# Moving the last projection's early tiles from RWKV's score stages into its inversions, with compact blocks summed on VectorE and filling products on TensorE

## The chip, the cores and the metric

The kernel runs on one core of a Trainium2 chip. The metric is the device time of one execution in microseconds. TensorE (PE) multiplies, VectorE (DVE), ScalarE (ACT) and GpSimd (POOL) work on elements, SyncE (SP) issues nearly all the DMAs. TensorE's clock is granted at one of two levels, 1.2 or 2.4 GHz; the profile gives it as a share of 2.4 GHz (PEclk).

## What is computed

Two transformer-like blocks in f32 on 512 tokens of width 1024. The first has dilated attention and a gated delta rule. The second has three mixers over 512 tokens plus 256 of context (HGRN2, RWKV-7, neighbourhood attention), whose outputs are joined and projected:

```python
xl = xl + g1l * (jnp.concatenate([a_lat, b_lat, c_lat], axis=-1) @ w_out[layer])
h2l = (rms_norm(xl, norm2_gain[layer]) * (1.0 + sc2l) + sh2l).reshape(-1, D_MODEL)
xl = xl + g2l * hierarchical_moe(h2l, *moe_w).reshape(xl.shape)
```

Here `b_lat` is RWKV's part, a scan forward and one backward over the tokens:

```python
sa = jnp.einsum('bhvk,bhk->bhv', s, kk_t)
s = s * w_t[:, :, None, :] - sa[..., None] * ak_t[:, :, None, :] + v_t[..., None] * k_t[:, :, None, :]
```

The kernel computes each scan in 6 chunks of 128 tokens. Within a chunk that takes the inverse of a unit triangular matrix, for 4 heads in each of 6 chunks. The mixture of experts has 32 experts, two chosen for each token; its weights, 6 MB for one expert, are all read.

## The kernel before, in words

**Stages.** `Stage` opens a block in which each engine has its own list of instructions; a block ends when every engine is through. `weave` puts several programs into one stage: each program yields places between 0 and 1 ahead of its steps, and `woven` merges them for each engine in the order of these places, at build time. The order is then fixed: an engine that waits for one program's step holds back the other's steps behind it. `in_turn` puts programs one behind the other.

**From the neighbourhood attention to the end.** For each direction d of RWKV, `rwkv_direction` runs:
- stage `ru`: `rwkv_rates`, then `rwkv_decays` with the transposes L2866 and, in it, `rwkv_scores`: twelve score units (6 chunks x 2), of small products of 64 x 64 (L3166, L3170), which VectorE masks out of PSUM (L3122, L3126) and for which ScalarE makes the exponentials (L3096 to L3107). Units use three slots of PSUM. Woven into this stage is the *filler* `early_project`: four of the eight output tiles of the projection, without RWKV's two rows of features. A tile is 6 products of 128 x 128 x 512 (L1321), given out in three chunks of two products, at the places 0.1 + 0.88 (i + k/6)/4. Its weights come by two DMAs of SP per tile into a ring of two slots; VectorE adds each tile into x (L1328).
- stage `ri`: `invert_stage` with `invert`, see below.
- stages `rw` (`rwkv_products`) and `rs` (`rwkv_scan`): the chunks' products, then six dependent steps between TensorE (L3026, and the read L3018) and VectorE (L3044, L3037).

Then follow stage `po2` (`rwkv_end`, a chain on VectorE with the products L2692 and the transposes L2698, and `last_project`, the remaining products L1353), stage `n4` (`last_norm` with L497 and L503, and `router` with L3203 to L3208) and stage `moe`. In `n4` SP requests the first eight tiles of the experts' weights, 2 MB each, into a ring of eight; in `moe` each further tile is requested when a tile has been used. `moe` begins with a gather (L3424) for two experts, then their products (L3439).

**The inversion.** Blocks of 8 x 8 on the diagonal are inverted row by row (`solve`), then four levels double the block up to 128. Six chunks go in two groups of three lanes. In `invert`, the first 0.4 (`PRELUDE`) is for the blocks: VectorE masks the matrices into `btw`, GpSimd those of group 1 into `yw`; `lay(g)` brings the blocks into compact form (96 columns) by 24 products with a small identity on TensorE (L1487, two passes each); `pack` subtracts the identity (L1548); `spread(g)` copies each row to all partitions by 7 products (L1493); `solve` has 7 rows of two steps (L1557, L1558); `begin` writes the inverse and its transpose (L1567, L1569). Behind it come 24 steps (2 groups x 4 levels x 3 lanes). A step is one batch of 64 x 64 products (L1519, at the top level L1516), a copy by ScalarE (L1537), a second batch (L1474, L1478, L1470) and an update by VectorE (L1602, L1603 and others). Group 1's rows are solved between the steps of group 0, one for each step. The same function serves the delta rule of the first block with `apart` false.

## Time and profile before

| | us |
|---|---|
| median of 3 runs | 2209.49 (2204.72 to 2212.16) |
| profiled execution | 2208.5 |
| its span | 2206.8 |
| TensorE busy | 2044.7 (93%), mean clock 0.956 |
| VectorE busy | 897.5 (41%) |
| ScalarE, GpSimd busy | 492.8, 102.4 |
| stages, by the trace: ru, ri, rw, rs of direction 0 | 60.1, 46.1, 29.3, 7.6 |
| the same of direction 1 | 60.4, 46.9, 32.7, 8.3 |
| po2, n4, moe | 34.4, 28.2, 508 |

"Busy" is the time in which an engine has an instruction under way; TensorE's ends are modelled, so that it seems fuller than it is. A stage's time here is from its first instruction to that of the next.

### The profile page before, as it was taken

To read this page: it belongs to the slowest core of one execution; us is meant where nothing else is said; L and a number is where in the kernel's file an instruction comes from. 1 tells how busy PE (TensorE), PEld (TensorE's weight loads), DVE (VectorE), ACT (ScalarE), POOL (GpSimd) and SP (SyncE) were. 2 spreads that over 40 slices of the span, in tenths; PEclk is the share of its full clock that TensorE was granted. 3 is DMA by queue.
4 is the path that set the end of the run, shared out by engine and by line. 5 is a ranking of instruction groups with operands and counts; after the bars stand their busy time and mean duration, and the time that the engine had idled before them with its cause. 6 is when DMAs were issued, how large, how long until landed. Compare 5 with 4: busy or idle time off the path is not lost. (4 is left out here: it accounts for less than half of the span.)

```text
span 2206.8 us, 29506 instructions
## 1 busy us (share of the span) xinstructions
PE 2044.7 (93%) x12320; PEld 1209.3 (55%) x12320; DVE 897.5 (41%) x1886; ACT 492.8 (22%) x988; POOL 102.4 (5%) x126
## 2 busy tenths in 40 slices
PE   8999999989999899999998998888877999999997
PEld 3445666536566334575694455684864555444543
DVE  6672064423452211458413677748644212111102
ACT  1000152142122102353122264325212110001011
POOL 0000000002220000000000000201200000000001
PEclk9999999999899999999999998898878999999999
DMA  4222200210010863111013010000007899999996
GB/s 163 76 76 76 76 20 30 68 48 29 29 31 29 324 272 117 55 67 49 29 57 119 21 38 23 9 7 25 2 20 291 367 427 425 425 424 425 426 425 281
DMA packets 51685, 325.64 MB, mean 148 GB/s; under 512 B 6368, under 2 KB 9056, under 8 KB 33248
## 3 DMA queue, kind: packets, MB, share of 16 engines
q1 hardware_dynamic: 50256, 319.01, 36.5%
q0 software_dynamic: 1152, 4.19, 0.5%
q8 instruction: 100, 1.64, 0.3%
q10 hardware_dynamic: 144, 0.52, 0.1%
q14 instruction: 33, 0.27, 0.0%
HBM read 311.65 MB, written 9.96 MB: 146 GB/s over the span
## 5 line engine op out<-in xcount | busy, mean ns | idle before, releaser
L3439 PE MATMUL psum<-m_ring,m_xg 128*64 128x512 f32 x1024 | 226.2, 596 | 19.0 <-issue 17.9
L246 PE MATMUL psum<-h,wring 128*128 128x512 f32 (+1 forms) x416 | 167.1, 550 | 9.9 <-PEq L93 4.8
L552 PE MATMUL psum<-x,wring 128*128 128x512 f32 x384 | 167.5, 599 | 7.4 <-DMA wring<-in_w1f 7.4
L3439 PEld LDWEIGHTS psum<-m_ring,m_xg 128*64 128x64 f32 x1024 | 76.9, 138 | 165.1 <-issue 163.8
L552 PEld LDWEIGHTS psum<-x,wring 128*128 128x128 f32 x384 | 73.7, 192 | 100.2 <-issue 91.5
L3424 PEld LDWEIGHTS psum<-m_sel,m_htok 128*128 128x128 f32 x1024 | 119.4, 195 | 13.7 <-issue 12.2
L3424 PE MATMUL psum<-m_sel,m_htok 128*128 128x128 f32 x1024 | 123.8, 280 | 1.4 <-DVE m_sel L3415 1.4
L246 PEld LDWEIGHTS psum<-h,wring 128*128 128x128 f32 x416 | 78.3, 195 | 76.5 <-issue 64.8
L3449 DVE TENSOR_TENSOR m_hid<-rstd,psum 64x512 f32<-64x512 f32 x32 | 22.1, 691 | 229.6 <-ACT rstd L3445 229.6
L3464 PE MATMUL psum<-m_ring,m_hid_t 128*64 128x512 f32 x512 | 113.4, 595 | 0.7 <-ACT m_hid_t L3656 0.7
L3445 ACT ACTIVATE rstd<-psum 64x512 f32<-64x512 f32 x32 | 18.8, 588 | 322.2 <-PE psum L3439 322.2
L2056 PE MATMUL psum<-h,wring 128*128 128x512 f32 x192 | 88.9, 619 | 0.9 <-PEq L93 0.7
L2557 PE MATMUL psum<-h,wring 128*128 128x512 f32 (+1 forms) x240 | 87.8, 515 | 1.3 <-PEq L93 1.2
L603 PE MATMUL psum<-wring,h 128*128 128x512 f32 x192 | 82.6, 592 | 0.0
L566 DVE TENSOR_TENSOR tmp<-psum,rstd 32x512 f32<-32x512 f32 x96 | 65.9, 687 | 35.9 <-PE psum L552 34.7
L246 PE MATMUL psum<-wring,h 128*128 128x128 f32 x704 | 80.2, 275 | 0.1
L246 PEld LDWEIGHTS psum<-wring,h 128*128 128x128 f32 x704 | 79.4, 192 | 1.2 <-issue 1.2
L3464 PEld LDWEIGHTS psum<-m_ring,m_hid_t 128*64 128x64 f32 x512 | 35.4, 137 | 66.6 <-issue 63.9
L892 DVE CUSTOM_DVE_ANT_0 s_sb<-psum,masks 128x256 f32<-128x256 f32 (+1 forms) x64 | 23.6, 405 | 114.5 <-PE psum L846 114.0
L603 PEld LDWEIGHTS psum<-wring,h 128*128 128x128 f32 x192 | 51.6, 269 | 30.9 <-issue 15.5
L2557 PEld LDWEIGHTS psum<-h,wring 128*128 128x128 f32 x240 | 46.2, 193 | 40.8 <-issue 38.5
L1087 PE MATMUL psum<-h,wring 128*128 128x512 f32 x128 | 66.0, 650 | 0.6 <-issue 0.5
(616 smaller groups left out, 3141.3 us busy)
## 6 DMA issues: line engine op xcount, KB each, us to landing
m_ring<-in_w_gate SPq DMA_DIRECT2D x32, 2048.0 KB, 25.7
m_ring<-in_w_up SPq DMA_DIRECT2D x32, 2048.0 KB, 28.0
m_ring<-in_w_down SPq DMA_DIRECT2D x64, 1024.0 KB, 25.4
wring<-in_w1f SPq DMA_DIRECT2D x60, 512.0 KB, 3.2
ada_ring<-in_w_ada SPq DMA_DIRECT2D x12, 2048.0 KB, 10.1
wring<-in_w2f SPq DMA_DIRECT2D x31, 512.0 KB, 3.2
expert_rows<-tmp SPq DMA_DIRECT2D x14, 512.0 KB, 27.7
wring<-in_w1v SPq DMA_DIRECT2D x12, 512.0 KB, 3.2
```

What stands on the lines that cost most here:

```text
L246: return nc.tensor.matmul(place(t, out), lhs, rhs, start=(k == 0), stop=(k == KD - 1))
L552: m = nc.tensor.matmul(K.psum[:, banks[t % 4]], ws.weights(first + t, k), h[:, k], start=(k == 0), stop=(k == KD - 1))
L566: nc.vector.tensor_tensor(K.tmp[to:to + quarter, t % 2], ps[of], sin[of], ALU.mult)
L603: m = nc.tensor.matmul(K.psum[:, banks[u]], tokens, weights[:, kk], start=(k == 0), stop=(k == KD - 1))
L892: ins = nc.vector.tensor_tensor_reduce(s_sb[:, u % 3, par, :n], K.psum[:, 2 * (u % 2) + par, :n], bias, HD ** -0.5, -3e38, ALU.add, ALU.ma ...
L1087: m = nc.tensor.matmul(K.psum[:, banks[i % 2]], ws.weights(first + i, k), (h, gated)[i % 2][:, k], start=(k == 0), stop=(k == nk - 1))
L2056: m = nc.tensor.matmul(K.psum[:, banks[t % 4]], ws.weights(first + t, k), h[:, k], start=(k == 0), stop=(k == KD - 1))
L2557: m = nc.tensor.matmul(K.psum[:, place(t, at), :n], ws.weights(first + t, k), h2[:, k, at:at + n], start=(k == 0), stop=(k == KD - 1))
L3424: m = nc.tensor.matmul(K.psum[:, GATHER + k // 4, at:at + n], h_tok[:, t, k * P:(k + 1) * P], W.sel[:, t].rearrange("p s n -> p (s n)")[:, ...
L3439: m = nc.tensor.matmul(K.psum[i * SLOTS:(i + 1) * SLOTS, UP + s], W.xg[:, k, s], w[:, k], start=(k == 0), stop=(k == KD - 1))
L3449: return nc.vector.tensor_tensor(W.hid[s * SLOTS:(s + 1) * SLOTS], W.sg[s][SLOTS:], K.psum[SLOTS:, UP + s], ALU.mult)
L3464: m = nc.tensor.matmul(K.psum[at, DOWN + dh], W.hid_t[:, f, at], w[:, f], start=(f == 0), stop=(f == FT - 1))
```

## The change

- In both directions the filler goes from stage `ru` to stage `ri`.
- In RWKV's inversions `lay` goes. `pack` sums the masked matrices over the block index on VectorE instead (`tensor_reduce` with a stride of 8), before any row is solved, for group 0 and 1; this gives the block's transpose, so the rows are solved in the opposite order and `begin` writes the pair in the opposite order. GpSimd's first mask and ScalarE's first copy wait for `packed` instead of `laid`. `spread(1)` stands behind the first step's products. The spreads share two banks of PSUM, as banks 6 and 7 are the filler's.
- `beats` issues products of the identity with ones into a bank that nobody reads: 13 in `last_norm`, 20 in `router`, 5, 27 and 6 in `rwkv_end`, and in each scan 4 and 2 before the steps' waits and 8 at the end.
- The delta rule's inversion keeps its steps and their order.

```diff
@@ -491,6 +491,7 @@
...
         yield 0.0
+        beats(nc, K, 6, 13)
         eng.wait_ge(sem["loaded"], 16 * len(loads))
@@ -1393,6 +1394,12 @@
...
+def beats(nc, K, bank, n):
+
+    for i in range(n):
+        nc.tensor.matmul(K.psum[:, bank, 0:P], K.ident, K.ones, start=True, stop=True)
+
+
 class Seeds:
@@ -1417,7 +1424,9 @@
...
     n_it = 4 * n_batch // lots
-    rows = range(SEED - 2, -1, -1) if upper else range(1, SEED)
+    rising = upper == apart
+    first, second = (0, 1) if apart else (1, 0)
+    rows = range(1, SEED) if rising else range(SEED - 2, -1, -1)
     per_bank = S // (n_it * SEED)
@@ -1428,7 +1437,7 @@
...
-        bank = K.psum[:, seed_banks[2 * g + i // per_bank]]
+        bank = K.psum[:, seed_banks[i // per_bank]]
         return bank[:, i % per_bank * n_it * SEED:(i % per_bank + 1) * n_it * SEED].rearrange("p (n c) -> p n c", c=SEED)
@@ -1452,7 +1461,7 @@
...
             if s == 0:
-                eng.wait_ge(sem["laid"], 1)
+                eng.wait_ge(sem["packed"] if apart else sem["laid"], 1)
             if s >= lanes:
@@ -1480,9 +1489,8 @@
...
             eng.wait_ge(sem["cut0"], 1)
-            if g == 1 or not apart:
-                eng.wait_ge(sem["cut"], 1)
-            for n, (x, lane, i) in enumerate((x, lane, i) for x in ((btw, yw)[g:g + 1] if apart else (btw, yw)) for lane in range(lanes) for i in range(4)):
+            eng.wait_ge(sem["cut"], 1)
+            for n, (x, lane, i) in enumerate((x, lane, i) for x in (btw, yw) for lane in range(lanes) for i in range(4)):
                 for h in halves:
@@ -1494,12 +1502,10 @@
...
         yield 0.0
-        lay(0)
+        if not apart:
+            lay(0)
         yield 0.2 * pre
         spread(0)
-        if apart:
-            lay(1)
-            spread(1)
         for s, (b, lv, lane) in enumerate(steps):
@@ -1518,6 +1524,8 @@
...
             m.then_inc(sem["y"], 1)
+            if apart and s == 0:
+                spread(1)
             yield when(s + 0.5)
@@ -1530,7 +1538,7 @@
...
             if s == 0:
-                eng.wait_ge(sem["laid"], lots)
+                eng.wait_ge(sem["packed"] if apart else sem["laid"], lots)
             if s >= lanes:
@@ -1544,6 +1552,12 @@
...
         def pack(g):
+            if apart:
+                eng.wait_ge(sem["cut"] if g else sem["cut0"], 1)
+                to = of_group(seeds.own, g)
+                link(nc.vector.tensor_reduce(to, (btw, yw)[g][:].rearrange("p l i (g c) -> p (l i) c g", c=SEED), AX.X, ALU.add))
+                nc.vector.tensor_tensor(to, to, over_rows(eye, n_it), ALU.subtract).then_inc(sem["packed"], 1)
+                return
             eng.wait_ge(sem["laid"], g + 1)
@@ -1551,8 +1565,8 @@
...
             r = rows[i]
-            cols = slice(r, SEED) if upper else slice(0, r + 1)
-            n = SEED - r if upper else r + 1
+            cols = slice(0, r + 1) if rising else slice(r, SEED)
+            n = r + 1 if rising else SEED - r
             x, part = of_group(seeds.x, g), of_group(seeds.t, g)[:, :, 0:n]
@@ -1564,9 +1578,9 @@
...
             seed = seeds.x[:, 4 * b:4 * b + 4].unsqueeze(2).broadcast_to([P, 4, HD // SEED, SEED])
-            link(nc.vector.tensor_tensor(wide(xw[:, lane, 1]), seed, wide(over_rows(own, 4)), ALU.mult))
+            link(nc.vector.tensor_tensor(wide(xw[:, lane, first]), seed, wide(over_rows(own, 4)), ALU.mult))
             flat = lambda x: x.rearrange("p i n -> p (i n)")
-            nc.vector.transpose(flat(xw[:, lane, 0]), flat(xw[:, lane, 1])).then_inc(sem["begun"], 1)
+            nc.vector.transpose(flat(xw[:, lane, second]), flat(xw[:, lane, first])).then_inc(sem["begun"], 1)
@@ -1575,12 +1589,12 @@
...
         pack(0)
+        if apart:
+            pack(1)
         eng.wait_ge(sem["eyed"], 1)
...
             solve(0, i)
-            if apart and i == 2:
-                pack(1)
         for s in range(lanes):
@@ -1609,9 +1623,9 @@
...
-def invert_stage(nc, K, name, at, xt, n_batch, early, work, seeds, lanes=4):
-
-    weave(nc, name, invert(nc, K, at, xt, n_batch, early, work, lanes, range(4), seeds, range(4, 8), True))
+def invert_stage(nc, K, name, at, xt, n_batch, early, work, seeds, filler, lanes=4):
+
+    weave(nc, name, invert(nc, K, at, xt, n_batch, early, work, lanes, range(4), seeds, range(4, 6), True), filler)
@@ -2686,6 +2700,7 @@
...
         yield 0.1
+        beats(nc, K, 0, 5)
         eng.wait_ge(sem["scaled"], 2)
@@ -2693,6 +2708,7 @@
...
             yield 0.75 + 0.2 * m
+            beats(nc, K, 0, 6 if m else 27)
             eng.wait_ge(sem["gated"], m + 1)
@@ -2739,11 +2755,11 @@
...
                              rwkv_scores(nc, K, d, r_, kk, kd, ak, both, bias, at, bt, cd, (lw[:], p_mix[:, 4:6]), p_mix[:, 8], range(6)))))
-        weave(nc, f"ru{d}", chain, filler)
+        weave(nc, f"ru{d}", chain)
     xt = sb("xt", [P, NCH, 4, P])
...
         invert_stage(nc, K, f"ri{d}", at, xt, NCH, d * HD, inverse_buffers(lambda n, shape: sb(n, shape, p2), "inv", 3),
-                     Seeds(rep, *(sb(n, [P, 4 * NCH, SEED], p2) for n in ("own", "seed", "part"))), lanes=3)
+                     Seeds(rep, *(sb(n, [P, 4 * NCH, SEED], p2) for n in ("own", "seed", "part"))), filler, lanes=3)
     with ExitStack() as p2:
@@ -3020,6 +3036,7 @@
...
             for i, j in enumerate(order):
+                beats(nc, K, 4, 4 if i == 0 else 2)
                 pe.wait_ge(sem["state"], i + 1)
@@ -3028,6 +3045,7 @@
...
                     n += 1
+            beats(nc, K, 4, 8)
@@ -3199,6 +3217,7 @@
...
         ranks = K.psum[:, bank, 0:N_EXP * TT].rearrange("p (e t) -> p e t", t=TT)
+        beats(nc, K, 6, 20)
         eng.wait_ge(sem["both"], 1)
...
```

## Rows read from the trace of the kernel before

**Rows 1.** Windows by stage; busy us (x instructions) of each engine, then TensorE's clock, DMA.

```profile
1344.41:1404.50 60.09, 49.59 (x376) 27.43 (x376) 48.26 (x86) 33.27 (x95) 8.20 (x12) 0.86 0.09 28
...
1404.50:1451.30 46.80, 41.51 (x851) 39.12 (x851) 31.59 (x91) 10.64 (x25) 16.10 (x22) 0.82 0.01 2
...
1422.00:1451.40 29.40, 26.17 (x666) 24.30 (x660) 24.00 (x67) 8.40 (x22) 9.46 (x13) 1.00 0.01 3
...
1712.50:1719.00 6.50, 6.50 (x32) 2.15 (x30) 0.69 (x1) 0.59 (x1) 0.00 (x0) 1.00 0.15 35
...
1917.00:2167.00 250.00, 232.07 (x1316) 118.83 (x1315) 28.82 (x48) 22.97 (x33) 0.00 (x0) 0.99 1.01 425
```

**Rows 2.** Timeline of direction 0: wide passes (TensorE) and what VectorE does with them.

```profile
1352.91 3.78 PE L1321 MATMUL psum<-mix_h,wo_ring 128*128 128x512 f32 x4
...
1379.19 1.98 PE L1321 MATMUL psum<-mix_h,wo_ring 128*128 128x512 f32 x4
...
1403.52 0.74 DVE L1328 SCALAR_TENSOR_TENSOR x<-psum,mod,x 128x512 f32<-128x512 f32 x1
```

**Rows 3.** Timeline of the two ru stages; in brackets the wait before.

```profile
1367.82 5.38 PE L2866 MATMUL psum<-const,r_at 128*128 128x128 f32 x24 [3.16 <-DVE r_at L2830]
...
1373.03 2.41 PE L1321 MATMUL psum<-mix_n,wo_ring 128*128 128x512 f32 x4
...
1378.86 0.59 ACT L3096 ACTIVATE p_mix<-r_c,r_bias 128x64 f32<-128x64 f32 x2 [3.02 <-PE psum L3170]
...
1521.48 0.59 ACT L3096 ACTIVATE p_mix<-r_c,r_bias 128x64 f32<-128x64 f32 x2 [2.39 <-PE psum L3170]
```

**Rows 4.** Timeline of direction 0's inversion up to its first update.

```profile
1404.58 1.13 DVE L1544 TENSOR_TENSOR r_invb<-r_at,level 128x768 f32<-128x768 f32 x1 [0.32 <-PEq L93]
...
1405.77 2.73 PE L1487 MATMUL psum<-level,r_invb 64*64 64x8 f32 x48 [3.53 <-DVE r_invb L1544]
...
1408.86 3.30 PE L1493 MATMUL psum<-r_own,r_rep 128*128 128x96 f32 x14 [0.36 <-DVE r_own L1548]
...
1418.49 1.97 PE L1519 MATMUL psum<-r_invx,r_invb 64*64 64x64 f32 x32
...
1421.36 0.42 DVE L1602 TENSOR_TENSOR r_invx<-r_invx,psum 128x256 f32<-128x256 f32 x1 [1.59 <-PE psum L1474]
```

**Rows 5.** One line: a strided reduction in the router.

```profile
L3228 DVE TENSOR_REDUCE m_scr<-m_lg x1: 377/377/377, 1690.6 to 1690.6; 128x32 f32<-128x128 f32 x1
```

**Rows 6.** Groups by line in the window of direction 0's inversion.

```profile
L1519 PE MATMUL psum<-r_invx,r_invb 64*64 64x64 f32 x288 | 13.2, 235 | 1.3 <-issue 0.5
```

**Rows 7.** Timeline of one step of that inversion.

```profile
1422.37 0.68 PE L1519 MATMUL psum<-r_invx,r_invb 64*64 64x64 f32 x16
...
1422.60 0.42 DVE L1602 TENSOR_TENSOR r_invx<-r_invx,psum 128x256 f32<-128x256 f32 x1
...
1422.85 0.66 PE L1474 MATMUL psum<-r_invy,r_invx 64*64 64x64 f32 x16
```

**Rows 8.** Timeline of the last projection, TensorE.

```profile
1637.38 3.57 PE L2692 MATMUL psum<-const,r_bonus 128*128 128x2 f32 x16 [2.25 <-DVE r_bonus L2662]
...
1647.77 1.12 PE L2698 MATMUL psum<-const,r_y 128*128 128x128 f32 x4 [6.82 <-DVE r_y L2685]
```

**Rows 9.** Timeline of last norm and router, TensorE.

```profile
1673.28 1.02 PE L497 MATMUL psum<-m_h,m_wr 128*36 128x512 f32 x2 [3.31 <-ACT m_h L487]
...
1675.24 1.92 PE L497 MATMUL psum<-m_h,m_wr 128*36 128x512 f32 x2
...
1694.36 0.76 PE L3203 MATMUL psum<-m_both,const 128*128 128x128 f32 x2 [6.25 <-DVE m_both L3262]
...
1696.06 1.89 PE L3208 MATMUL psum<-m_both,const 128*128 128x32 f32 x8
```

**Rows 10.** The chain that ended last: start, us, what; the first two gathers of the experts.

```profile
1699.32 10.13 PE psum L3424 x64
...
1724.51 3.77 PE psum L3424 x32
```

## The prediction

> **What bounds the kernel now.** I read the windows by stage first. From 1917 to 2167 us the DMA engines stand at a share of 1.01 with 425 GB/s [rows 1] (the windows from 1720 on look the same): the expert weights stream without a break, and the end of the kernel follows that stream. Between 1712.5 and 1719.0 it rests (share 0.15): the ring of eight tiles is full and waits for the first expert's products. So what comes before counts in full, down to that first product; behind it only the stream does.
>
> Ahead of it lie, per direction, a stage of rates, decays and scores ("ru", 60 us), the inversion ("ri", 46 us), products and scan, and then the last projection. ru is VectorE's: 48.3 of 60.1 us busy, and what it waits for is mostly ScalarE. In ri TensorE has 41.5 of 46.8 us, at a granted clock of 0.82 [rows 1].
>
> **The moved tiles.** One direction has 4 tiles x 6 products x 2 passes (an f32 product is two instructions) = 48 passes of 512 columns. Four take 1.98 us at 2.4 GHz, or 0.43 us each in a run, and 3.78 us at 1.2 GHz [rows 2]. That is 20.6 us of TensorE, and four 0.74 us steps (L1328) of VectorE.
>
> *What ru gives back.* The passes lay beside VectorE's work, so only this returns. Chunks of four passes stand before the first two score units, and ScalarE waited 3.02 us (direction 0) and 2.39 us (direction 1) for what is behind them [rows 3]. Without them that wait shrinks by about 2.0 us; the rest of it is VectorE's. Two of the four L1328 are in VectorE's full stretch, 0.67 us each, one of them the last step of the stage; the others fall in its waits. Near the end 0.3 us more. Direction 0: 2.0 + 1.3 + 0.3 = 3.6 us. In direction 1 the transposes L2866 ran warm only because wide passes preceded them; cold they take 5.38 us for 24 [rows 3], which eats the 2.0 us: 2.1 us with some from the rates. Sum **-5.7 us** (bounds -2 and -9).
>
> Whether the score products then start cold depends on the transposes. Four wide passes right behind them take 2.41 us [rows 3], so the clock rose during the first; those that began cold at 1352.91 took 3.78 us [rows 2]. The transposes had helped it up, and I take warm scores. By the Trainium skill ("TensorE: Matmul & The Clock Gate", Part 4, PE-mode transpose) the full clock does not engage for transposes; by that rule the first two units of each direction run cold, and the time is some 2 us above mine. These rows speak against it.
>
> *What ri pays, up to its first step.* Before: mask L1544, 48 narrow passes L1487 (2.73 us), a subtraction, 14 passes L1493 (3.30 us at half clock), the same again for group 1, and the first step product at 1418.49, **13.9 us** after the start at 1404.56 [rows 4]. After: mask 1.13 us, then VectorE's sum over 768 elements. No row has it. From below it is the mask of the same 768 elements (1.13 us); from above the strided reduction of 128 elements at 0.38 us, of which some 0.25 us goes with the elements: six times that and the rest, 1.6 us [rows 5]. I take 1.5 us, since its access is strided too. With the subtraction and hand-overs (0.36 us between L1487's end and L1493 [rows 4], 0.1 us more) the spread starts at +3.1 us (before +4.3) and ends at +6.4, cold. VectorE could have the first step ready at +10.9. But the filler's places 0.10, 0.17, 0.25, 0.32 and 0.39 lie before the steps' 0.40, so five chunks (20 passes) stand in TensorE's queue ahead of it. Some 4 us of them run cold, as after 1352.91 (4.7 passes), 15.3 x 0.43 = 6.6 us warm: first step at **+17.0 us**, 3.1 us later. Behind it comes the second spread (14 passes warm, 1.65 us); the old first steps were cold, though, with the first update 2.87 us after the first product [rows 4] against some 3.4 now. Sum **+3.6 us**. GpSimd's masks wait for the first sum instead of L1487, earlier than before: 0.
>
> *The steps.* Seven chunks of 1.72 us = 12.0 us are put between 24 steps. The steps' own passes are 720 (288 of L1519 [rows 6], 336 of L1474 and L1478, 96 of L1470 and L1516), at 16 in 0.49 us [rows 7]: 22.0 us in a stretch of 29.4 us [rows 1]. So 7.4 us are free, and the steps grow by at least 12.0 - 7.4 = 4.6 us, at most by all 12.0. Updates follow each other in 1.24 us [rows 4, 7], VectorE full and TensorE only 0.3 us ahead; a chunk in front of a step starves VectorE by 1.72 - 0.3, and in the third level TensorE is full itself. That is nearer the upper end, but the top level has idle time to give: I take 8.2 us. Every step and every copy of ScalarE behind a chunk waits for it; that is this price. The last L1328 comes after the last update, +0.7 us. The weights' DMAs (two per tile, the first four at once) land before their chunk, and nothing else is in SP's queue: 0. ri: 3.6 + 8.2 + 0.7 = **+12.5 us** per direction, +25.0 us (bounds +13 and +33).
>
> **The filling products.** One is 128 x 128 x 128, two passes; in sequence 32 passes take 3.77 us warm [rows 10], so 0.23 us for one, and 0.45 us cold.
> - Scans: six before the first step (1.35 us in 0.6 us of waiting): +0.7. Two per step just exceed the gap: +0.3. Eight at the end outlast VectorE's last sum by 1.2 us, and the stage ends with its last engine. 2.2 us each, less 1.0 us for scan 1's cold steps: **+3.4 us** (0 to +5).
> - Last projection: 16 passes L2692 take 3.57 us cold, and VectorE waits 1.0 us for them; that goes. The transposes (1.12 us, cold) give 0.45 us [rows 8], the first wide passes 0.75 us. The 27 fillers take 6.2 us from 1639 and are hidden before 1647.8 while the clock is up. **-2.2 us** (-3 to +5).
> - Last norm and router: 13 fillers (2.9 us) fit before the first L497, 20 (4.6 us) in the 6.25 us before L3203. The norm's cold pair, 1.92 against 1.02 us, and what hangs on it give 1.5 us; the rank products up to L3208's end, 3.6 us cold, 1.8 us [rows 9]; the first gather 10.13 - 2 x 3.77 = 2.6 us [rows 10]. Of these 5.9 us the resting stream lets 6.5 x 0.85 = 5.5 us through [rows 1]: **-5.5 us** (0 to -5.5).
> The GDN inversion keeps its order: 0.
>
> **Sum.** +25.0 - 5.7 + 3.4 - 2.2 - 5.5 = +15.0 us on the profiled execution's 2208.5 us (span 2206.8), 1 us below the median 2209.49. 2208.5 + 15.0 = 2223.5; I say **2223 us**. A measurement of this kernel tells 0.3%, 6.6 us, from no change.
>
> **The rivals.**
> - *The chunks slip into TensorE's free time.* Place: ri's steps. If the 64 x 64 passes have slack in their three lanes, a chunk costs only what exceeds the free 7.4 us (+4.6), and if the clock rises with the spread, the start costs 1.6 us less: +7.3 each, -10.4 in all: 2213, not slower. It decides at some 0.9 us per chunk. For it: VectorE is busy 24.0 of 29.4 us [rows 1]. Against: its update hangs on the product just before it. Chance 0.17; with ru at its -9 as well and a shorter start 2201, another 0.08.
> - *The fillers run cold.* If the clock falls before the 27, they take 12.1 us from 1641 to 1653, 5.3 us past the wait, and the -2.2 go: 2231. For it: L2692 is cold. 0.10.
> - *The fillers don't hold the clock*, so the change does not do what it says: without the router's 5.5 us 2229. 0.12.
> - *ru becomes TensorE's.* Without wide passes its clock sags and cold score units reach VectorE's turn: +1 us in each of four turns per direction, 2231. 0.06.
> - My forecast: 0.47.
>
> **The numbers.** Slower by over 0.3% (above 2216.1) takes the forecast but its lower edge, and the three last rivals: 0.74. Within 0.3% (2202.9 to 2216.1): the first rival and that edge, 0.17. Faster: 0.09. The range 2207 to 2233 leaves out the fast tail and sums of two bad cases.
>
> **What would show it.** Right: ri some 12 us longer each with L1321 in it, its first L1519 later than +13.9 us, VectorE idle behind each chunk; ru 3 us shorter; no DMA rest after 1712. Wrong: that L1519 earlier, or an inversion under 50 us; L2698 waiting for the 27; a clock of 0.5 in the router.

## The result, and the profile after

The changed kernel takes **2237.84 us** (median of 4 runs, 2233.57 to 2240.24) against 2207.10 us for the kernel before in the same session (4 runs, 2204.71 to 2212.16): the ratio is 1.0127, 95% interval 1.0107 to 1.0148, so it is about 28 us slower (31 us by the two medians). The forecast was 2223 us with a range of 2207 to 2233. The sign was right and the size was not: half of the loss was not in the sum, and the median lies 5 us outside the range. The profiled execution has a span of 2236.5 us, 29.7 us above the 2206.8 us of before.

Where the 29.7 us went can be read by lining up the same instructions of both traces. This table gives the length of each stage in us, from the start of its first instruction (rw: the first product that reads r_vT and r_bt; scan: VectorE's first; the two numbers of ru are the part up to ScalarE's second table load and the rest; "norm" runs from the last projection's first L1371, L1370 before, to the first copy of L521, L520 before, "router" from there to the first selection of an expert's rows). The differences are of the unrounded times.

```
                      before        changed       difference
start of ru, dir. 0   1344.4        1345.4        +1.0
ru, direction 0       9.5 + 50.7    6.7 + 47.5    -6.0
ri, direction 0       46.3          63.3          +16.9
rw, direction 0       29.1          32.7          +3.6
scan, direction 0     7.5           9.2           +1.7
ru, direction 1       9.3 + 51.2    6.7 + 51.7    -2.1
ri, direction 1       47.2          66.2          +19.0
rw, direction 1       32.5          33.1          +0.6
scan, direction 1     8.3           9.5           +1.2
last projection       18.7          16.1          -2.6
norm                  20.8          20.4          -0.3
router                23.2          20.3          -2.9
experts to the end    508.3         507.7         -0.6
```

The two inversions alone hold 36.0 us. Windows by stage of the changed kernel (columns as in [rows 1]; ru and ri of direction 0, the first 4 us and the whole of the products stage behind it, ri of direction 1, a stretch inside that one, and a stretch of the expert stream):

```profile
1345.40:1399.60 54.20, 25.34 (x328) 19.88 (x328) 45.51 (x82) 33.41 (x95) 8.23 (x13) 0.71 0.00 1
1399.60:1462.90 63.30, 55.60 (x799) 39.17 (x800) 38.07 (x97) 10.65 (x25) 16.36 (x22) 0.93 0.08 27
1462.90:1466.90 4.00, 4.00 (x24) 4.00 (x23) 0.00 (x0) 1.19 (x2) 0.00 (x0) 0.56 0.02 4
1462.90:1495.60 32.70, 31.97 (x264) 30.75 (x263) 7.07 (x18) 8.70 (x16) 0.00 (x0) 0.90 0.01 2
...
1563.20:1629.40 66.20, 57.68 (x799) 40.05 (x800) 38.86 (x97) 10.60 (x25) 16.04 (x22) 0.89 0.08 25
1607.00:1611.00 4.00, 4.00 (x24) 1.66 (x22) 0.18 (x1) 0.38 (x1) 0.72 (x1) 0.61 0.00 0
...
1745.00:1747.50 2.50, 2.50 (x14) 0.82 (x12) 0.00 (x0) 0.59 (x1) 0.00 (x0) 1.00 0.34 144
```

Against [rows 1]: TensorE's busy time moved from ru (49.6 to 25.3 us) to ri (41.5 in 46.8 us before, 55.6 in 63.3 us now). VectorE's, which is the work that makes progress in ri, grew from 31.6 to 38.1 us only. The rest of the weight stream ahead of the first expert is 2.50 x 0.66 = 1.65 us long now, 5.5 us before [rows 1].

The timeline shows the start of direction 0's inversion (TensorE, and the first update on VectorE) ...

```profile
1402.87 3.31 PE L1501 MATMUL psum<-r_own,r_rep 128*128 128x96 f32 x14 [4.93 <-DVE r_own L1559]
...
1405.96 3.31 PE L1322 MATMUL psum<-mix_h,wo_ring 128*128 128x512 f32 x4
...
1416.06 0.68 PE L1525 MATMUL psum<-r_invx,r_invb 64*64 64x64 f32 x16
1416.68 1.80 PE L1501 MATMUL psum<-r_own,r_rep 128*128 128x96 f32 x14
...
1419.60 0.42 DVE L1616 TENSOR_TENSOR r_invx<-r_invx,psum 128x256 f32<-128x256 f32 x1 [6.11 <-PE psum L1483]
```

... and one chunk among its steps:

```profile
1441.77 0.68 PE L1525 MATMUL psum<-r_invx,r_invb 64*64 64x64 f32 x16
1441.84 0.42 DVE L1616 TENSOR_TENSOR r_invx<-r_invx,psum 128x256 f32<-128x256 f32 x1 [0.18 <-PE psum L1483]
...
1442.38 1.98 PE L1322 MATMUL psum<-mix_h,wo_ring 128*128 128x512 f32 x4
...
1444.29 0.68 PE L1483 MATMUL psum<-r_invy,r_invx 64*64 64x64 f32 x16
...
1445.02 0.42 DVE L1616 TENSOR_TENSOR r_invx<-r_invx,psum 128x256 f32<-128x256 f32 x1 [2.28 <-PE psum L1483]
```

The first step product stands at +16.5 us and the first update at +20.0 us (before: +13.9 and +16.8), so the start cost 3.2 us: the forecast's 3.6 us holds. The loss is behind it. The chunk keeps TensorE from the steps for 1444.29 - 1442.38 = **1.91 us**, ScalarE, GpSimd and VectorE finish what they have (VectorE's transpose ends 0.4 us into the chunk) and run dry, and VectorE's updates stand 3.18 us apart, where the steady distance is 1.24 us [rows 4, 7]: 1.94 us for one chunk. From the first update to the next stage it is 43.3 us against 29.5 us, **+13.8 us for seven chunks** and the last tile's L1329, which now stands behind the last update (0.8 us: from that update to the next stage it is 1.76 us against 0.98); and in direction 1 46.1 against 30.4 us, +15.7 us, with a spell at a clock of 0.61 in which a chunk took twice as long.

### The profile page after: what moved, and what is told of

It is laid out like the page before. It is cut to its first block and busy times, and to the rows that moved or that the text cites. A ratio compares the mean times of both kernels' runs of the same rounds, so it can differ in the third digit from the quotient of the medians.

```text
span 2236.5 us, 29583 instructions
## 1 busy us (share of the span) xinstructions
PE 2058.6 (92%) x12358; PEld 1226.1 (55%) x12358; DVE 905.5 (40%) x1890; ACT 493.2 (22%) x988; POOL 102.6 (5%) x126
## 5 line engine op out<-in xcount | busy, mean ns | idle before, releaser
L3458 PE MATMUL psum<-m_ring,m_xg 128*64 128x512 f32 x1024 | 231.3, 608 | 15.9 <-issue 14.8
L604 PEld LDWEIGHTS psum<-wring,h 128*128 128x128 f32 x192 | 51.7, 269 | 30.8 <-issue 15.5
L2571 PEld LDWEIGHTS psum<-h,wring 128*128 128x128 f32 x240 | 46.1, 193 | 40.3 <-issue 38.0
## 6 DMA issues: line engine op xcount, KB each, us to landing
m_ring<-in_w_gate SPq DMA_DIRECT2D x32, 2048.0 KB, 25.3
m_ring<-in_w_down SPq DMA_DIRECT2D x64, 1024.0 KB, 25.3
```

Of the source, the lines that this page charges most:

```text
L604: m = nc.tensor.matmul(K.psum[:, banks[u]], tokens, weights[:, kk], start=(k == 0), stop=(k == KD - 1))
L2571: m = nc.tensor.matmul(K.psum[:, place(t, at), :n], ws.weights(first + t, k), h2[:, k, at:at + n], start=(k == 0), stop=(k == KD - 1))
L3458: m = nc.tensor.matmul(K.psum[i * SLOTS:(i + 1) * SLOTS, UP + s], W.xg[:, k, s], w[:, k], start=(k == 0), stop=(k == KD - 1))
```

## The experiments

All ratios are to runs of the kernel before on the same chip. The variants were run in three groups, experiments 1 to 4, 5 to 8, and 9 and 10; the kernel before had medians of 2209.6, 2209.1 and 2209.2 us in them, and 2207.1 us beside the changed kernel. Across these groups the ratios are the better comparison; medians alone are uncertain by some 2 us. "Steps" is the time from the first update to the next stage, for direction 0 and 1; "first update" counts from the stage's start.

```
                       us       ratio (95%)             first update   steps         rw
before                 2207.1   1                       16.8 / 16.8    29.5 / 30.4   29.1 / 32.5
changed                2237.8   1.0127 (1.0107-1.0148)  20.0 / 20.1    43.3 / 46.1   32.7 / 33.1
tiles left out         2199.9   0.9954 (0.9938-0.9970)  16.5 / 17.6    29.7 / 30.9   32.1 / 30.8
tiles back in ru       2200.3   0.9960 (0.9944-0.9976)  17.6 / 17.6    30.5 / 31.0   32.7 / 30.8
... scans plain        2199.7   0.9970 (0.9948-0.9992)  17.2 / 17.1    29.8 / 30.8   32.7 / 32.1
no fillers             2232.4   1.0101 (1.0085-1.0118)  19.5 / 19.1    43.3 / 44.4   32.7 / 31.7
one product a piece    2226.1   1.0081 (1.0056-1.0105)  19.3 / 20.2    41.4 / 41.3   31.1 / 29.2
whole tiles            2232.3   1.0111 (1.0084-1.0138)  21.2 / 21.8    41.1 / 42.0   32.7 / 32.5
all ahead of the steps 2226.7   1.0076 (1.0051-1.0101)  32.0 / 31.9    30.8 / 30.9   30.7 / 32.5
fillers at ri's end    2230.5   1.0095 (1.0071-1.0118)  19.4 / 19.9    43.9 / 46.5   29.5 / 29.2
spread early           2197.5   0.9939 (0.9917-0.9961)  14.1 / 14.1    30.8 / 30.8   32.4 / 32.5
... and ri's end       2192.3   0.9920 (0.9901-0.9939)  14.1 / 14.1    32.1 / 32.0   29.5 / 29.2
... and ri's start     2190.1   0.9926 (0.9904-0.9948)  12.6 / 12.6    31.0 / 31.3   29.5 / 29.2
```

**1. The tiles left out.**

```diff
-                     Seeds(rep, *(...)), filler, lanes=3)
+                     Seeds(rep, *(...)), lanes=3)
```

Neither their products nor their vector steps are done anywhere, so the result lacks them; only the time is of use.

> The changed kernel without the projection's early tiles anywhere: both their products and their four vector steps per direction are left out, so this is the inversion with VectorE's sums and all filling products. Theory (the chunks explain the whole loss): the inversion then loses its 7 chunks among the steps, which cost 17.0 us in direction 0 and 16.3 us in direction 1 in the trace of the changed kernel (2.4 us each where the product itself is 1.7), and its first step comes at about +11 us after the stage's start instead of +16.5; with the first steps cold again some 21 us less per direction: 2195 us, the inversion at 44 to 45 us. Rival (the sums and the second spread behind the first step cost something themselves): the inversion stays above its 46.1 us of before, and the time is above 2203 us.

2199.9 us: the tiles cost 38 us where they are, 2199.9 against 2237.8 (and 1.0127 against 0.9954). Of these 34.8 us are in the two inversions. The rival's bound of 2203 us was not reached, but it was right about the inversion, which takes 46.2 and 48.5 us and not 44 to 45. Its start tells why (direction 0):

```profile
1414.13 1.12 PE L1525 MATMUL psum<-r_invx,r_invb 64*64 64x64 f32 x16 [4.70 <-DVE r_invx L1583]
...
1415.18 3.00 PE L1501 MATMUL psum<-r_own,r_rep 128*128 128x96 f32 x14
...
1418.11 0.68 PE L1525 MATMUL psum<-r_invx,r_invb 64*64 64x64 f32 x16
...
1419.31 0.42 DVE L1616 TENSOR_TENSOR r_invx<-r_invx,psum 128x256 f32<-128x256 f32 x1 [3.75 <-PE psum L1483]
```

The first step product comes at +11.3 us, 2.6 us sooner than before, thanks to VectorE's sums. Then the second spread stands between it and the next product for 3.00 us, and the first update is where it was (+16.5 us; in direction 1, 0.8 us later than before). The change gives with the sums and takes with the place of the spread.

**2. The tiles back in the old stages** (and out of the inversions, as in 1), sums and fillers kept.

```diff
-        weave(nc, f"ru{d}", chain)
+        weave(nc, f"ru{d}", chain, filler)
```

> The changed kernel with the early tiles woven into the rates, decays and scores again, where they were before; sums and filling products stay. Theory: those stages get back the 6.0 and 2.1 us that they had lost, and nothing else changes against the kernel without the tiles: 2203 us, below the 2207 of the kernel before, since the sums give about 2.5 us per direction. Rival (the 8.1 us came from the clock of this one execution and not from the tiles): the same time as without the tiles, 2195 us. Rival (the sums give nothing): 2208 us or more.

2200.3 us: 0.4 us above the kernel without tiles, less than the runs of one kernel differ. So the rival holds for most of the 8.1 us, and the same tiles that cost 38 us in the inversions cost a few us at most in ru. The 2.9 and 2.6 us of the 8.1 that ru had given back in the table above are its first part, 9.5 or 6.7 us long; here it is 6.7 us twice with the tiles in ru, and 9.5 us in direction 0 without them. That part is a matter of the clock (last section). The rest of direction 0's ru is 46.3 us without tiles and 49.1 us with them, that of direction 1 is 51.9 and 52.3 us: up to 3 us in the profiles, which the medians don't show. All thirteen profiles give more. The rest of direction 0's ru depends on how its first part ran: behind a slow one it is 50.6 us with tiles and 46.3 us without (one profile of five: 47.2), behind a fast one 49.0 to 49.1 and 47.5 us. In direction 1, behind a fast first part, it is 52.3 us with and 50.9 to 51.9 us without. So compared like with like the tiles cost ru 1.5 to 4.3 us in direction 0 and 0.4 to 1.4 us in direction 1.

**3. The scans without fillers**, otherwise as 2.

```diff
-                beats(nc, K, 4, 4 if i == 0 else 2)
...
-            beats(nc, K, 4, 8)
```

> As the kernel with the tiles back in their old stages, and also without the filling products in the two scans. In the trace of the changed kernel the scans are 1.7 and 0.6 us longer than before. Theory: both go, 2201 us. Rival (the fillers there keep the clock up for the stage that follows): the stage behind each scan gets longer by as much, 2203 us or more.

2199.7 us. The scans are 8.3 us long each instead of 9.2 and 9.5, 2.0 us less; of the median only 0.5 us is left, the ratio even goes the other way (0.9970 against 0.9960), and the intervals can't tell the two apart. What the scans' fillers might do for the stage behind them is not seen here: the first part of direction 1's ru is 6.7 us with and without them. Over all profiles it is 6.7 us in the seven with these fillers and in four of the six without, 9.3 us (the kernel before) and 10.8 us in the other two; the rival is not tested further.

**4. No fillers at all** (those of the scans go as in 3), tiles in the inversions.

```diff
-        beats(nc, K, 6, 13)
...
-        beats(nc, K, 0, 5)
...
-            beats(nc, K, 0, 6 if m else 27)
...
-        beats(nc, K, 6, 20)
```

> The changed kernel without any filling product; the early tiles stay in the inversions. Theory, from the lag between the two traces: the scans give back 2.3 us, the last projection costs 2.8 us more and the last norm and router 3.9 us more: 2242 us. Rival (the fillers do not hold the clock where it counts): 2236 us or less. Rival (the weight stream hides what the norm and router gain): 2238 us.

2232.4 us, so the theory's 2242 us is wrong, and the first rival's bound was met. In the profile the stages did as expected in kind: last projection 18.9 us (16.1 with fillers), router 22.0 us (20.3), scans 0.8 and 0.4 us shorter. But ri and rw of direction 1 were 2.7 and 1.4 us shorter too, without the cold spell of the changed kernel's profile, and the first part of direction 0's ru was 2.7 us longer; the profiled execution (2237.5 us) was the slowest of its four. The two intervals, 1.0085 to 1.0118 and 1.0107 to 1.0148, overlap: what the fillers as a whole gain or lose isn't settled by these runs. The 2.6 us in the last projection is the firm part: 16.1 us in all eleven profiles with fillers, 18.7 and 18.9 us in the two without.

**5. One product a piece.** Does a short piece slip into TensorE's waits where a chunk can't?

```diff
-                if k % 2 == 0:
-                    yield 0.1 + 0.88 * (i + k / 6) / n
+                yield 0.1 + 0.88 * (i + k / 6) / n
```

> The changed kernel with the early tiles cut finer: each product (two passes) has its own place, so 24 pieces per direction instead of 12 chunks; 9 of them fall before the first step and 15 among the steps. In the trace of the changed kernel a chunk of four passes keeps TensorE from the steps for 1.91 us (1.72 of passes and 0.19 us at its start) and costs them 1.97 us in direction 0. Theory (nothing of a chunk fits into TensorE's waits; its length and its start are paid in full): 15 pieces of 0.86 + 0.19 us are 15.8 us against 13.8 us, less two passes before the steps: 1.1 us more per direction, 2240 us. Rival (a piece of 0.86 us slips into TensorE's free 7.4 us where a long chunk can't): 15.8 - 7.4 = 8.4 us instead of 13.8 us, 2226 us.

2226.1 us, what the rival had said, though not for its reason alone. From the timeline, one piece:

```profile
1441.32 0.42 DVE L1615 TENSOR_TENSOR r_invx<-r_invx,psum 128x256 f32<-128x256 f32 x1 [0.80 <-PE psum L1482]
...
1441.67 1.13 PE L1321 MATMUL psum<-mix_h,wo_ring 128*128 128x512 f32 x2
...
1442.72 0.68 PE L1482 MATMUL psum<-r_invy,r_invx 64*64 64x64 f32 x16
...
1443.45 0.42 DVE L1615 TENSOR_TENSOR r_invx<-r_invx,psum 128x256 f32<-128x256 f32 x1 [1.24 <-PE psum L1482]
```

It holds TensorE for 1.05 us, as expected, and the updates stand 2.13 us apart, 0.89 us more than the steady 1.24. Among the steps 15 pieces cost 41.4 - 30.8 = 10.6 us, where 30.8 us is the steps' time with no chunk in them (experiment 7): 0.35 us a pass, against 12.5 us / 28 = 0.45 us in the changed kernel. The 30.8 us were measured with a clock of 0.94, though; from 29.7 us, the steps at full clock, and without the 0.8 us of the last L1329, it is 0.36 us against 0.46 us. A pass alone takes 0.43 us, so some 15 to 20% slips in, not the 7.4 us. Per direction ri is 2.7 and 4.6 us shorter, the rival had 5.4. Another 1.6 and 3.9 us came from the products stage behind, which stayed warm in direction 1.

**6. Whole tiles**: two pieces of 12 passes among the steps instead of seven of four.

```diff
-                if k % 2 == 0:
-                    yield 0.1 + 0.88 * (i + k / 6) / n
+                if k == 0:
+                    yield 0.1 + 0.88 * i / n
```

> The changed kernel with the early tiles in one piece each (12 passes): two tiles before the first step, two among the steps. Theory (length and start are paid in full): among the steps 2 x (5.16 + 0.19) = 10.7 us instead of 13.8 us, before them four passes more, 1.7 us: 1.4 us less per direction, 2235 us. Rival (each interruption costs some 0.5 us more, since the three lanes have to fill again): five interruptions fewer give another 2.5 us per direction, 2230 us. Rival (VectorE keeps working through a short chunk but not through 5.2 us): each of the two costs more than its length, above 2240 us.

2232.3 us, between theory and first rival. The steps tell them apart: 41.1 - 30.8 = 10.3 us for 24 passes, 0.43 us each; from 29.7 us and without the last L1329 it is 10.6 us, where theory had 10.7. No extra price for an interruption beyond the 0.19 us at its start is seen, and none for a long one. (In direction 1 it is 42.0 us, at a mean clock of 0.96.)

**7. All twelve chunks ahead of the steps.**

```diff
-                    yield 0.1 + 0.88 * (i + k / 6) / n
+                    yield 0.1 + 0.28 * (i + k / 6) / n
...
-            yield min(1.0, 0.1 + 0.88 * (i + 1.1) / n)
+            yield 0.1 + 0.28 * (i + 1.1) / n
```

> The changed kernel with all 12 chunks of the early tiles ahead of the inversion's first step. Theory: the steps run as in the kernel without tiles, 13.8 us shorter in direction 0 and 15.8 us in direction 1, and their start is 28 passes of 0.43 us later, 12.0 us: 2237.8 - 1.8 - 3.8 = 2232 us; the first step product at about +28 us. Rival (weights, two tiles of ring and the vector step that frees a bank, hold the chunks up): the first step is later than +30 us, 2240 us or more.

2226.7 us. The first step product comes at +28.5 us, as worked out, and the steps take **30.8 and 30.9 us**, within 0.1 us of each other and in the range of the kernels without tiles (29.7 to 31.0). The inversion as a whole is 62.9 and 62.8 us, 0.4 and 3.4 us below the changed kernel, where 1.8 and 3.8 were expected; the rest of the median's 11 us lies outside it (start of ru 2.7 us, rw 2.6 us). Yet ahead of the steps not all of the tiles' length is paid: the inversions are 16.7 and 14.3 us longer than without tiles (46.2 and 48.5 us) for 20.6 us of passes each, since some of them stand where TensorE waited 4.7 us for the first step. Among the steps it is their whole length.

The windows from the first update to the next stage, direction 0: the kernel before, the tiles back in ru, this one, the changed kernel.

```profile
1421.36:1450.89 29.53, 26.30 (x675) 24.43 (x671) 24.60 (x68) 8.40 (x22) 9.46 (x13) 0.99 0.01 3
1415.45:1445.96 30.51, 27.44 (x675) 25.60 (x672) 24.57 (x68) 8.40 (x22) 9.46 (x13) 0.94 0.01 3
1428.91:1459.76 30.85, 27.41 (x675) 25.65 (x669) 24.61 (x68) 8.42 (x22) 9.77 (x14) 0.94 0.01 3
1419.60:1462.87 43.27, 38.84 (x702) 28.45 (x697) 26.50 (x71) 8.40 (x22) 10.01 (x14) 1.00 0.04 11
```

In this direction the steps without chunks and without fillers among them take 29.5 to 29.8 us at a clock of 0.99 or 1.00 and 30.5 to 30.9 us at 0.94. So the changed kernel's 43.3 us, at 1.00, is best held against 29.5 to 29.8 us.

**8. The second spread early**: the kernel of experiment 3, with the spread of the second group right behind the first in two PSUM banks that the tiles don't need there.

```diff
         spread(0)
+        if apart:
+            spread(1)
...
-            if apart and s == 0:
-                spread(1)
...
-        bank = K.psum[:, seed_banks[i // per_bank]]
+        bank = K.psum[:, seed_banks[(2 * g if apart else 0) + i // per_bank]]
```

The inversion gets the four banks 4 to 7 for its spreads.

> As the kernel without fillers in the scans and with the tiles back in their old stages (2199.7 us), and the second group's spread right behind the first one, in two more PSUM banks that the tiles no longer need there, instead of behind the first step product. In the trace of that kernel the first step comes at +11.3 us after the stage's start, but behind it stand 14 spread passes at half clock (3.30 us), and the first update starts only at +17.6 us, against +16.8 us before the change. Theory: the spread goes into TensorE's idle time while VectorE solves the first group, the first update comes about 2.9 us after the first product, +14.2 us, and the inversion is 3.4 us shorter per direction: 2193 us. Rival (VectorE is what the steps wait for, and the gain is lost when it solves the second group): 2200 us.

The mechanism is as expected: first update at +14.1 us in both directions, 3.0 us sooner than in experiment 3, and ri 44.9 us twice (47.0 and 47.9). The median fell by 2.2 us only, to 2197.5 us, while the ratios of experiment 3 and this one, 0.9970 and 0.9939, are 6.8 us apart; the intervals of the two overlap, so that the gain in the whole is not settled. In this profile ru's first part was 9.7 us instead of 6.7.

**9. Fillers at the end of the inversion**, to hold the clock into the products stage; on the changed kernel and on that of experiment 8.

```diff
             yield when(s)
+            if apart and s >= total - 2:
+                beats(nc, K, seed_banks[0], 2)
...
         products(total - 1)
+        if apart:
+            beats(nc, K, seed_banks[0], 4)
```

> The changed kernel with a few filling products more, at the end of each inversion: two ahead of each of the last two step products, four behind the last one. The products stage behind the inversion took 32.7 and 33.1 us in the changed kernel and 29.1 us in direction 0 of the kernel before, where its clock stayed up. Theory (the clock falls because TensorE is sparse at the end of the inversion): the granted clock stays 1.0 there, that stage takes 29 us in both directions, and with some 0.5 us for the fillers it is 3 us less per direction: 2232 us. Rival (the clock falls whatever the fillers do, or by chance): the stage stays at 32 to 33 us in at least one direction, 2236 us or more.

> The same fillers at the end of the inversion, in the kernel with the early second spread and the tiles in their old stages (2197.5 us), whose products stage took 32.4 and 32.5 us. Theory: 29 us each, 2192 us. Rival (chance, or no effect): 2197 us, with one of the two stages still above 32 us.

2230.5 us and 2192.3 us. The windows of the products stage in the first of them, both directions:

```profile
1463.60:1493.10 29.50, 28.77 (x264) 27.55 (x263) 7.06 (x17) 8.70 (x16) 0.00 (x0) 1.00 0.01 1
1626.20:1655.40 29.20, 28.42 (x261) 27.14 (x259) 8.75 (x21) 7.16 (x12) 0.00 (x0) 1.00 0.01 1
```

A clock of 1.00 throughout, 3.2 and 3.9 us less, and the inversion 0.1 us longer in each direction: in the stage it is as theory had it. The median fell by 7.3 us; the intervals of the ratios just overlap. On the kernel of experiment 8 the stage has the same 29.5 and 29.2 us, but the inversion grew by 1.4 and 1.3 us there (why it does so only there wasn't tried); the median is 5.2 us lower, with overlapping intervals again. The profiled execution was the slowest of its six (2201.0 us): the first parts of its two ru took 9.7 and 10.8 us.

**10. Fillers at the start as well**, on the second kernel of 9: seven before the first spread, fifteen between the second and the first step product.

```diff
+        if apart:
+            beats(nc, K, banks[0], 7)
...
             spread(1)
+            beats(nc, K, banks[0], 15)
```

> As that, and fillers where TensorE waits at the start of the inversion: seven before the first spread, fifteen between the second spread and the first step product. In the kernel with the early second spread alone that start runs at half clock, the first update comes at +14.1 us. Theory: the clock is up by the second spread, the first one is over 0.3 to 1 us sooner, the steps start warm and the first update comes at +12 us: another 2 us per direction, 2188 us. Rival (VectorE's solve sets the first step and the fillers stand in its way): the first update at +14 us or later, 2192 us or more.

```profile
1402.55 3.21 PE L1400 MATMUL psum<-const 128*128 128x128 f32 x14 [2.35 <-PEq L93]
...
1405.81 1.80 PE L1501 MATMUL psum<-r_own,r_rep 128*128 128x96 f32 x14
...
1413.21 1.15 PE L1532 MATMUL psum<-r_invx,r_invb 64*64 64x64 f32 x32
...
1415.11 0.42 DVE L1623 TENSOR_TENSOR r_invx<-r_invx,psum 128x256 f32<-128x256 f32 x1 [1.12 <-PE psum L1483]
```

The first spread takes 1.80 us instead of 3.3, the first step comes at +10.7 us and the first update at +12.6 us, 1.5 us sooner; ri is 43.6 and 43.9 us, the shortest of all. 2190.1 us, 2.2 us below experiment 9; by the ratios, 0.9926 and 0.9920, nothing is gained, so only the stages show it, not the whole. Both kernels lie clearly below the kernel before and the changed one. This is the version to keep: against the kernel before on the same chip (2209.2) it is 19 us faster by the medians and 16 us by the ratio, 0.9926 (0.9904 to 0.9948).

## Why the prediction was wrong, point by point

- **ru, -5.7 us forecast, -8.1 measured.** Most of it does not belong to the tiles: 5.5 us are the first part of each ru, whose clock differed between two executions. Direction 0's rest gave 3.1 us, near the 3.6 forecast; direction 1's became 0.6 us longer, where 2.1 us less had been forecast. Compared like with like (experiment 2) moving the tiles out gives 1.5 to 4.3 us in direction 0 and 0.4 to 1.4 us in direction 1, and 0.4 us by medians; the term had the right sign and about the right size in direction 0, and was too large in direction 1. That the measured 8.1 us lies within its bounds is luck. The transposes of direction 1 did run cold, as forecast: 4.93 us from the first to the last, 2.57 us before.
- **Start of ri, +3.6 forecast, +3.2 measured** (first step at +16.5, forecast +17.0). VectorE's sum took 1.54 us (1.5 forecast), the spread starts at +3.3 (+3.1). Right, with all terms.
- **The steps, +8.2 and +0.7 forecast, together +13.8 and +15.7 measured. This is the step that failed.** The forecast took the 7.4 us in which TensorE is idle among the steps as room, and chose a value between "all of it is filled" (4.6) and "none" (12.0). Both ends were wrong; the +0.7 for the last L1328 was right (0.8 measured). The waits are no room: TensorE waits there for VectorE, which waits for TensorE's last product, and the queue runs in order, so while a chunk runs the others soon stand still. The forecast had said so itself (a chunk "starves VectorE by 1.72 - 0.3" us) and then let the top level give time back; it took no account of the start either, and one chunk moved the updates by 1.94 us. Experiments 6 and 7 show it: 0.43 us a pass in pieces of 12, and 30.8 us for the steps with the chunks out of them. And the upper end was too low, because a chunk was costed at its four passes, 1.72 us, where TensorE is away for 1.91 us. Against the steps without chunks at the same clock (29.5 to 29.8 us, experiment 7), and without the last L1328, seven chunks cost 12.7 to 13.0 us in direction 0, 1.8 to 1.9 us each. In direction 1 it is 14.1 to 14.7 us (46.1 less 30.4 to 31.0 and 1.0 for the last L1328), with one chunk cold, 3.4 us long. Why the steps without chunks take some 1 us more in direction 1 than in direction 0 at nearly the same clock stays open.
- **What was not in the sum: the clock behind the inversion.** rw takes 29.1 us warm and 32.7 us cold; before, direction 0 had it warm, after, neither. It cost 4.2 us, and the forecast said nothing of it. Experiment 9 shows that eight fillers among the sparse last steps hold the clock, in all four stages tried (and in both of experiment 10); so it is lost at the end of the inversion.
- **The scans, +3.4 forecast, +2.9 measured; the last projection, -2.2 forecast, -2.6 measured.** Both sizes are right. But the 27 fillers did not all run warm, as assumed for the last projection:

```profile
1675.50:1677.50 2.00, 2.00 (x10) 2.00 (x11) 1.93 (x4) 1.23 (x2) 0.00 (x0) 0.50 0.74 233
1679.50:1683.20 3.70, 3.70 (x35) 3.70 (x35) 3.56 (x6) 0.00 (x0) 0.00 (x0) 1.00 0.00 0
```

  They took 7.66 us, not 6.2, and the transposes behind them (L2714) began 1.00 us after the start of VectorE's last step ahead of them instead of 0.75. It is so in six of the eleven profiles with these fillers (7.7 to 7.9 us; 6.3 us in the others), and the first L1371 stands 16.1 us behind the stage's start in all eleven. So the rival "the fillers run cold" was right about a fall of the clock and wrong about its price, 5.3 us: it cost the stage nothing.
- **Norm and router, -5.5 forecast, -3.2 measured up to the first expert** and 0.6 us behind it. The ranks were quicker (L3227 takes 1.07 us, L3208 before 1.89 us [rows 9]), but the first gather still takes 9.03 us, not 7.5. What the stream let through is 5.5 - 1.65 = 3.9 us, as the rest of the stream tells.
- **The transposes and the clock.** The forecast took the first score units to run warm. By the Trainium skill ("TensorE: Matmul & The Clock Gate", Part 4, PE-mode transpose) the full clock does not engage for transposes. Here neither the rule nor the forecast is borne out. The windows over direction 0's 24 transposes (1367.22 to 1371.98) and what follows:

```profile
1367.20:1369.70 2.50, 2.48 (x12) 2.50 (x13) 1.51 (x2) 0.90 (x3) 1.99 (x2) 0.50 0.02 7
1369.70:1372.00 2.30, 2.27 (x14) 2.03 (x12) 0.88 (x2) 1.02 (x2) 0.00 (x0) 0.67 0.00 0
1372.00:1374.60 2.60, 0.68 (x35) 0.71 (x39) 2.59 (x7) 2.60 (x12) 0.93 (x1) 1.00 0.01 3
1374.60:1379.50 4.90, 3.00 (x73) 2.43 (x64) 4.14 (x10) 4.56 (x18) 1.89 (x4) 0.50 0.02 3
```

  The granted clock rose within a run of nothing but transposes, against the rule (and with wide passes ahead of them the same 24 ran at the full clock from end to end, 2.57 us, as in experiment 2); then TensorE was busy for 0.68 of 2.60 us and the clock fell again, so the first score units ran cold after all, against the forecast. Since VectorE's chain is the bound there, it cost little: the rest of this ru was 3.1 us shorter all the same.
- **The rivals.** "The chunks slip into TensorE's free time" is refuted for chunks of four passes and true to some 15 to 20% for pieces of two. "The fillers don't hold the clock" is refuted for the norm and the router (1.00 in their stretches); in the last projection it fell once, as shown. "ru becomes TensorE's" is refuted: its clock did sag, 0.71 and 0.64, and direction 0 got shorter. No case of the forecast could reach 2238 us: the upper bound of the two inversions, +33 us, is itself 3 us short of the 36.0 measured, and the clock behind them was no term at all.

## What to carry to other kernels

Idle time of an in-order engine that sits in a loop with another engine is latency, not room: here work woven into it in pieces of four or more passes cost its full length, and a little for its start, while the same work beside a stage that another engine fills cost a few us of 41. Before filling such gaps, ask who waits for the very next instruction in that queue. A change that makes one step earlier is worth only what the next one behind it in the queue lets through, as the sums showed until the second spread was moved out of their way.

## What the runs showed that was not expected

The granted clock behind a sparse stretch can differ between executions of the same work; why is not known. Ahead of ru of direction 0 both kernels run the same work; the windows of the 5 us before and behind the start, first the changed kernel,

```profile
1340.40:1345.40 5.00, 3.23 (x45) 2.61 (x45) 1.99 (x6) 0.75 (x3) 0.00 (x0) 1.00 0.00 0
1345.40:1350.40 5.00, 4.97 (x15) 2.62 (x16) 2.29 (x2) 4.09 (x7) 0.00 (x0) 1.00 0.00 0
```

then the kernel before:

```profile
1339.40:1344.40 5.00, 3.21 (x45) 2.61 (x45) 1.99 (x6) 0.76 (x3) 0.00 (x0) 1.00 0.00 0
1344.40:1349.40 5.00, 4.99 (x11) 2.73 (x12) 2.28 (x2) 3.36 (x5) 0.00 (x0) 0.72 0.53 157
```

With 3.23 and 3.21 us of TensorE's work in 5 us the one kept the full clock and the other lost it, and sixteen passes took 5.51 or 8.40 us. The same first part of ru is 6.6 or 6.7 us long in five of the thirteen profiled executions and 9.3 to 9.8 us in the other eight, with and without tiles in either. In direction 1 it is 6.7 us in eleven of them. So one execution against another carries differences of some 3 us at such places, and the runs of one kernel spread accordingly (2186.6 to 2201.0 us in experiment 9). A term below that size, read off two profiles, needs the same place in several executions, or fillers that take the difference away, as at the end of the inversion: the six products stages of experiments 9 and 10, with fillers ahead of them, took 29.2 to 29.5 us, and in every profile without them at least one of the two took over 31 us.
